# Retention in a Trainium2 layer kernel: a chunked recurrence in place of the quadratic form, with the gate projection inside its forward pass

**Profile.** The page is one execution under the profiler, slowest core; times in us unless marked ns, Lnnn a source line. Parts: engine busy times, 40 slices in busy tenths (PEclk is TensorE's granted clock), DMA queues, the critical chain, the costliest instruction groups (busy, mean ns, idle before and its releaser), DMA issues.

```text
span 4027.9 us, 49014 instructions; the slowest of 8 cores (4001.4 to 4027.9 us)
## 1 busy us (share of the span) xinstructions
PE 2515.2 (62%) x15552; PEld 1579.3 (39%) x15552; DVE 1737.8 (43%) x2966; ACT 1341.8 (33%) x3063; POOL 515.8 (13%) x526
## 2 busy tenths in 40 slices
PE   7358679688688536556366363663646635394974
PEld 7335354263263325334153251532524424142431
DVE  0432524415425365564654646656466465010111
ACT  0233242341331325344263352543525435111121
POOL 0020120111201011010110111101101011303213
PEclk9579899899899757767577686776867767697997
DMA  4320110210200100101001000010000000414113
GB/s 134 105 76 17 52 56 6 65 38 11 80 11 17 54 6 6 37 1 33 10 1 42 1 26 17 1 43 1 22 21 1 27 1 28 150 63 146 63 56 133
DMA packets 143692, 166.85 MB, mean 41 GB/s; under 512 B 5072, under 2 KB 128464, under 8 KB 143312
## 3 DMA queue, kind: packets, MB, share of 16 engines
q1 hardware_dynamic: 138960, 146.94, 11.9%
q0 software_dynamic: 4480, 16.78, 1.1%
HBM read 138.54 MB, written 25.17 MB: 41 GB/s over the span
## 4 chain that ended last, share of the span: by engine, by line
PE 43%; DVE 24%; ACT 12%; issue 10%; DMA 5%; POOL 3%; DVEq 1%; ACTq 0%; SPq 0%; POOLq 0%
DVE s_acc L776 8%; PE ps_all L617 7%; PE ps_all L505 6%; PE ps_all L1047 6%; ACT s_Dec L913 5%; PE ps_all L899 4%; PE ps_all L741 3%; PE ps_all L600 3%; DVE s_S L858 3%; PE ps_all L1054 3%; PE ps_all L439 2%; PE ps_all L288 2%; PE ps_all L760 2%; DMA s_xF<-x 2%; PE ps_all L797 1%
## 5 line engine op out<-in xcount | busy, mean ns | idle before, releaser
L606 DVE TENSOR_TENSOR s_M<-ps_all,s_Th 128x512 bf16<-128x512 f32 x320 | 216.0, 689 | 438.9 <-PE ps_all L600 438.8
L913 ACT ACTIVATE s_Dec<-ps_all,s_nacum 128x128 f32<-128x128 f32 x1024 | 372.8, 366 | 96.0 <-PE ps_all L903 10.3
L856 PE MATMUL ps_all<-s_raw,s_B_tm 128*128 128x256 bf16 x272 | 98.5, 374 | 411.4 <-POOL s_raw L841 275.8
L617 PE MATMUL ps_all<-s_Vt,s_M 128*128 128x512 bf16 x1280 | 336.5, 391 | 27.4 <-DVE s_M L606 15.3
L899 PEld LDWEIGHTS ps_all<-s_ssdc,s_a 128*128 128x128 f32 x2048 | 339.7, 234 | 16.7
L776 DVE SCALAR_TENSOR_TENSOR s_acc<-s_raw,s_vecs,s_acc 128x2308 f32<-128x2308 f32 x128 | 335.6, 2622 | 14.0 <-DVE s_acc L776 0.9
L899 PE MATMUL ps_all<-s_ssdc,s_a 128*128 128x128 f32 x2048 | 337.3, 319 | 0.0
L1047 PE MATMUL ps_all<-s_yblk,s_wA 128*128 128x512 bf16 x1024 | 235.2, 383 | 133.3 <-DMA s_yblk<-yrT_scr 79.0
L760 PE MATMUL ps_all<-s_hT,s_wbfS 128*128 128x512 bf16 (+1 forms) x1216 | 277.3, 393 | 27.3 <-ACT s_wbfS L225 27.3
L505 PE MATMUL ps_all<-s_wbfR,s_hT 128*128 128x256 bf16 x2176 | 248.1, 277 | 44.8 <-ACT s_wbfR L225 29.5
L505 PEld LDWEIGHTS ps_all<-s_wbfR,s_hT 128*128 128x128 bf16 x2176 | 214.7, 99 | 78.3 <-issue 51.0
(11 more groups left out here) (155 smaller groups left out, 4267.4 us busy)
## 6 DMA issues: line engine op xcount, KB each, us to landing
s_wstR<-w_in SPq DMA_DIRECT2D x24, 1024.0 KB, 5.5
s_wstS<-w_in SPq DMA_DIRECT2D x32, 512.0 KB, 3.9
s_wst<-w_mod SPq DMA_DIRECT2D x12, 1024.0 KB, 5.2
s_dl<-dlt SPq DMA_DIRECT2D x32, 280.0 KB, 3.0
s_xt<-x SPq DMA_DIRECT2D x16, 512.0 KB, 3.7
yrT_scr<-s_yT POOLq DMA_DIRECT2D x16, 512.0 KB, 3.4
s_wstS<-w_in SPq DMA_DIRECT2D x8, 1024.0 KB, 5.2
ysT_scr<-s_ysT POOLq DMA_DIRECT2D x8, 1024.0 KB, 6.7
```

Of the source, the lines that this page charges most:

```text
L606: P.op("vector", lambda e, pss=pss, Mv=Mv, x0=x0: e.tensor_tensor(out=Mv[:], in0=pss[:], in1=Th[:, x0:x0 + 512], op=ALU.mult), reads=[pssb ...
L617: ins = e.matmul(psy[qt][:], lhsT=Mv[:, qt * 128:(qt + 1) * 128], rhs=Vt[:, kt, :], start=(ki == 0), stop=(ki == nk - 1))
L856: P.op("tensor", lambda e, d=d, t=t, bi=bi: e.matmul(bank(bi)[:, 0:256], lhsT=B_tm[:, t, :], rhs=xw_all[:, d, t, :], start=True, stop=True ...
L913: P.op("scalar", lambda e, Dec=Dec, d=d, r=r, q=q, t=t, sbk=sbk: e.activation(out=Dec[:, d, r, :], in_=bank(sbk[d])[:, r * 128:(r + 1) * 1 ...
```

**Starting point.**

| what | value |
|---|---|
| median of 3 runs | 4035.08 us (4027.17 to 4113.29) |
| the profiled execution, its own time | listed only by its span; the fastest of the 3 runs is 4027.17 us |
| its span in the profile (slowest core) | 4027.9 us |
| TensorE matmul busy | 2515.2 us (62%), 15552 instructions |
| VectorE busy | 1737.8 us (43%) |
| ScalarE busy | 1341.8 us (33%) |
| GpSimd busy | 515.8 us (13%) |
| mean TensorE clock granted to the cores | 0.789 to 0.795 |

**Computes.**

```python
def bidir_scan(q_c, k_c, v_c, a_c, q_l, k_l, v_l, a_l):
    # context scans alone per direction; each latent scan starts from that direction's final context state
    yc_f, sc_f = chunk_scan(q_c, k_c, v_c[0], a_c[0], s0, True)      # h_t = exp(a) h_{t-1} + k_t v_t^T, y_t = q_t h_t
    yl_f, _    = chunk_scan(q_l, k_l, v_l[0], a_l[0], sc_f, True)
    yc_b, sc_b = chunk_scan(flip(q_c), flip(k_c), flip(v_c[1]), flip(a_c[1]), s0, False)
    yl_b, _    = chunk_scan(flip(q_l), flip(k_l), flip(v_l[1]), flip(a_l[1]), sc_b, False)
    return yc_f + flip(yc_b), yl_f + flip(yl_b)
...
    log_gamma = jax.nn.log_sigmoid(p['ret_decay'])
    rq_l, rk_l, rv_l, ra_l = retention_inputs(q_l, k_l, v_l, log_gamma, rope)   # q / 16, rope on q and k
    yr_c, yr_l = bidir_scan(rq_c, rk_c, rv_c, ra_c, rq_l, rk_l, rv_l, ra_l)
...
    yr = ((yr - mu) * lax.rsqrt(var + EPS)).reshape(b, L, RET_V) * p['ret_gn_w']   # mean and variance over a head's 512
    o_ret = (yr * jax.nn.silu(g_ret)) @ p['w_ret_o']
```

**Modification.** Each head's retention now works in chunks of 256 tokens. A state of 256x512 for each direction is kept in fp32 in SBUF, and a bf16 copy of it is the matmul operand. Behind the K and Q projections, a backward pass goes from the context through chunks 7 to 0: it projects V of a chunk with 512-column matmuls, transposes K, scales it by decay columns for both directions, and updates the backward state, whose copies for all chunks are kept. The forward pass goes through chunks 0 to 7: it makes the 256x256 score block of the chunk itself, multiplies by a 128x512 mask, scales Q by decay rows for both directions, updates the forward state, and adds the three products (scores with V, Q with either state) in one PSUM bank for each 128 tokens. The gate is projected chunk by chunk in this pass, and group norm, gate and transposes follow chunk by chunk. Masks and decay factors of all heads are computed once at the start of the phase. The blocks of K and Q projection keep their instructions; their PSUM ring has 6 banks in place of 5, and K and Q weights of the next head are loaded during the forward pass.

```diff
-            Gs = sb("Gs", [128, 16, 512], BF16, ph)
-            Th = sb("Th", [128, STRIP], F32, ph)
...
+            wK = sb("wK", [128, 8, 256], BF16, ph)
+            wQ = sb("wQ", [128, 8, 256], BF16, ph)
+            wV = sb("wV", [128, 8, 512], BF16, ph)
+            wGt = sb("wGt", [128, 8, 512], BF16, ph)
+            wKb, wQb = Buf("wK"), Buf("wQ")
+            wVb, wGtb = [Buf("wV0"), Buf("wV1")], [Buf("wG0"), Buf("wG1")]
+            Th = sb("Th", [128, 4, 512], F32, ph)
+            rowfb = sb("rowfb", [128, 4, 2, 256], F32, ph)
+            wcol = sb("wcol", [128, 4, 4], F32, ph)
+            gC = sb("gC", [128, 8], F32, ph)
+            Kf = sb("Kf", [128, 8, 2, 256], BF16, ph)
+            kfb = [Buf("kf") for _ in range(8)]
+            Kb_ring = Ring([sb("Kb%d" % i, [128, 2, 256], BF16, ph) for i in range(2)], "Kb")
+            Sb = sb("Sb", [128, 8, 1024], BF16, ph)
+            sbb = [Buf("Sb") for _ in range(8)]
+            Sf_ring = Ring([sb("Sf%d" % i, [128, 1024], BF16, ph) for i in range(2)], "Sf")
+            S32 = [sb("S32_%d" % i, [128, 1024], F32, ph) for i in range(2)]
+            s32b = [Buf("S32f"), Buf("S32b")]
+            M_ring = Ring([sb("M%d" % i, [128, 512], BF16, ph) for i in range(2)], "M")
+            Qs_ring = Ring([sb("Qs%d" % i, [128, 2, 2, 256], BF16, ph) for i in range(2)], "Qs")
+            xsb_ring = Ring([sb("xsb%d" % i, [128, 512], BF16, ph) for i in range(2)], "xsb")
...
+            kq_ring = bank_ring([0, 1, 2, 3, 4, 5])
+            v_ring = bank_ring([2, 3, 4, 5])
+            g_ring = bank_ring([4, 5])
+            psU = bank(0, 2)
+            psUb = pbR[0:2]
+            pst = bank(7).bitcast(BF16)
...
+            load_kq(0)
+                lb = lg[:, 4 + h:5 + h]
+                lf = lg[:, h:h + 1]
+                P.op("scalar", lambda e, h=h, lb=lb: e.activation(out=Th[:, h, :], in_=retc[:, 0:512], func=AF.Identity, scale=lb), reads=[rcb], writes=[tabb])
+                P.op("vector", lambda e, h=h: e.scalar_tensor_tensor(out=Th[:, h, :], in0=retc[:, 0:512], scalar=nlg[:, h:h + 1], in1=Th[:, h, :],
+                                                                    op0=ALU.mult, op1=ALU.max), reads=[rcb, tabb], writes=[tabb])
+                P.op("scalar", lambda e, h=h: e.activation(out=Th[:, h, :], in_=Th[:, h, :], func=AF.Exp, scale=-1.0), reads=[tabb], writes=[tabb])
+                for d, sc in ((0, lf), (1, lb)):
+                    P.op("scalar", lambda e, h=h, d=d, sc=sc: e.activation(out=rowfb[:, h, d, :], in_=retc[:, 512 + d * 256:512 + (d + 1) * 256], func=AF.Exp, scale=sc),
+                         reads=[rcb], writes=[tabb])
+                    P.op("scalar", lambda e, h=h, d=d, sc=sc: e.activation(out=wcol[:, h, d * 2:d * 2 + 2], in_=rex4[:, d * 2:d * 2 + 2], func=AF.Exp, scale=sc),
+                         reads=[rcb], writes=[tabb])
+            P.op("scalar", lambda e: e.activation(out=gC[:], in_=lg[:], func=AF.Exp, scale=256.0), writes=[tabb])
...
+            def proj512(ring, wt, wbufs, t):
+                psp, pspb = ring.next()
+                def mmp(e):
+                    ins = None
+                    for kc in range(8):
+                        ins = e.matmul(psp[:], lhsT=hT[:, kc, t * 128:(t + 1) * 128], rhs=wt[:, kc, :], start=(kc == 0), stop=(kc == 7))
+                    return ins
+                P.op("tensor", mmp, reads=wbufs, writes=[pspb])
+                return psp, pspb
+            def state_step(d, first, lhs, lhsb, c, copy_to, copyb, h):
+                ts = tiles(c)
+                def mmu(e):
+                    ins = None
+                    for dk in range(2):
+                        for jt in range(2):
+                            ins = e.matmul(psU[:, dk * 512:(dk + 1) * 512], lhsT=lhs[:, jt, dk * 128:(dk + 1) * 128], rhs=Vt[:, ts[jt], :],
+                                           start=(jt == 0), stop=(jt == 1))
+                    return ins
+                P.op("tensor", mmu, reads=[lhsb, vtb[ts[0]], vtb[ts[1]]], writes=psUb)
+                g = gC[:, d * 4 + h:d * 4 + h + 1]
+                if first:
+                    P.op("vector", lambda e: e.tensor_copy(out=S32[d][:], in_=psU), reads=psUb, writes=[s32b[d]])
+                else:
+                    P.op("vector", lambda e: e.scalar_tensor_tensor(out=S32[d][:], in0=S32[d][:], scalar=g, in1=psU, op0=ALU.mult, op1=ALU.add),
+                         reads=psUb + [s32b[d], tabb], writes=[s32b[d]])
+                P.op("scalar", lambda e: e.activation(out=copy_to, in_=S32[d][:], func=AF.Copy), reads=[s32b[d]], writes=[copyb])
...
+                order = [-1] + list(range(7, -1, -1))
+                def vproj(c):
+                    for t in tiles(c):
+                        psp, pspb = proj512(v_ring, wV, wVb, t)
+                        P.op("scalar", lambda e, psp=psp, t=t: e.activation(out=Vt[:, t, :], in_=psp[:], func=AF.Copy), reads=[pspb], writes=[vtb[t]])
+                def ktm(c):
+                    ts = tiles(c)
+                    def tr4(e):
+                        ins = None
+                        for jt in range(2):
+                            for dc in range(2):
+                                o = jt * 256 + dc * 128
+                                ins = e.transpose(pst[:, o:o + 128], KT[:, dc, ts[jt] * 128:(ts[jt] + 1) * 128], identb[:])
+                        return ins
+                    P.op("tensor", tr4, reads=[kbuf(c)], writes=[pbR[7]])
+                    kb, kbb = Kb_ring.next()
+                    if c != 0:
+                        for jt in range(2):
+                            P.op("vector", lambda e, jt=jt: e.tensor_scalar(out=kb[:, jt, :], in0=pst[:, jt * 256:(jt + 1) * 256],
+                                                                           scalar1=wcol[:, h, 2 + jt:3 + jt], scalar2=None, op0=ALU.mult),
+                                 reads=[pbR[7], tabb], writes=[kbb])
+                    if c != 7:
+                        for jt in range(2):
+                            P.op("scalar", lambda e, jt=jt: e.activation(out=Kf[:, c + 1, jt, :], in_=pst[:, jt * 256:(jt + 1) * 256], func=AF.Copy,
+                                                                        scale=wcol[:, h, jt:jt + 1]), reads=[pbR[7], tabb], writes=[kfb[c + 1]])
+                    return kb, kbb
+                vproj(-1)
+                hnd = ktm(-1)
+                kq_stage2(*kq_pending)
+                Sf_next = Sf_ring.next()
+                for i, c in enumerate(order):
+                    if i + 1 < len(order):
+                        nx = order[i + 1]
+                        vproj(nx)
+                        nhnd = ktm(nx)
+                    if i == 2 or i == 4:
+                        load_half(4096 + h * 512, wGt, wGtb, i // 2 - 1)
+                    if c != 0:
+                        dest = 7 if c < 0 else c - 1
+                        state_step(1, c < 0, hnd[0], hnd[1], c, Sb[:, dest, :], sbb[dest], h)
+                    if c < 0:
+                        state_step(0, True, Kf[:, 0, :, :], kfb[0], c, Sf_next[0][:], Sf_next[1], h)
+                    hnd = nhnd
+                def scores(c):
+                    ts = tiles(c)
+                    pss = bank(6)
+                    def mms(e):
+                        ins = None
+                        for jt in range(2):
+                            for dc in range(2):
+                                ins = e.matmul(pss[:, jt * 256:(jt + 1) * 256], lhsT=KT[:, dc, ts[jt] * 128:(ts[jt] + 1) * 128],
+                                               rhs=QT[:, dc, c * 256:(c + 1) * 256], start=(dc == 0), stop=(dc == 1))
+                        return ins
+                    P.op("tensor", mms, reads=[kbuf(c), qtb[c]], writes=[pbR[6]])
+                    M, Mb = M_ring.next()
+                    P.op("vector", lambda e: e.tensor_tensor(out=M[:], in0=pss[:], in1=Th[:, h, :], op=ALU.mult), reads=[pbR[6], tabb], writes=[Mb])
+                    Qs, Qsb = Qs_ring.next()
+                    for d in range(2):
+                        P.op("gpsimd", lambda e, d=d: e.tensor_tensor(
+                            out=Qs[:, d, :, :], in0=QT[:, :, c * 256:(c + 1) * 256],
+                            in1=rowfb[:, h, d, :].unsqueeze(1).broadcast_to([128, 2, 256]), op=ALU.mult), reads=[qtb[c], tabb], writes=[Qsb])
+                    return M, Mb, Qs, Qsb
+                def gproj(c):
+                    out = []
+                    for t in tiles(c):
+                        psp, pspb = proj512(g_ring, wGt, wGtb, t)
+                        gs, gsb = gs_ring.next()
+                        P.op("scalar", lambda e, psp=psp, gs=gs: e.activation(out=gs[:], in_=psp[:], func=AF.Silu), reads=[pspb], writes=[gsb])
+                        out.append((gs, gsb))
+                    return out
+                def yout(c, M, Mb, Qs, Qsb, Sfv, Sfb):
+                    ts = tiles(c)
+                    sl = (c % 2) * 2
```

(144 more changed lines are left out.)

161 lines of the change are left out of this document (46 added, 115 removed).

**Predicted.** The prediction took TensorE to bound the retention phase: 44 + 45 + 74 + 12 = 175 us a head against 270, so 95 x 4 = 380 us less, 3650 us. Range 3570 to 3750 us.

**Effect.** New time over old: 0.8932, so faster.

| what | before | after |
|---|---|---|
| median of 6 runs | 4074.18 us (4027.17 to 4117.99) | 3641.74 us (3594.90 to 3747.33) |
| ratio, 95% interval | 1 | 0.8932 (0.8908 to 0.8956) |
| profiled execution: its time, its span | span 4027.9 us | 3602.66 us, span 3601.3 us |
| `phase_R` on TensorE, first K matmul to the next phase | 239.3 to 1326.7, 1087 us (1082 to 1087 us on the 8 cores) | 223.1 to 915.3, 692 us (691 to 693 us on the 8 cores) |

In some executions of any kernel here the cores of a die get a lower TensorE clock; the medians contain such runs, the ratio does not, and the profile of after that is shown is a second one, taken without it. 0.8932 of 4031 us (the median of before in the last comparison) is 3600 us, 430 us less. The kernel was predicted at 3650 us.

The account below looks back on a forecast made before the run.

Parts of the forecast that it names:

- 0.217 us for each: Query blocks before: price of a 512-column matmul on TensorE, from 18 score and 36 value matmuls passing in 11.7 us.
- The sum: Retention phase, per head: 44 + 45 + 74 + 12 = 175 us against 270, so 380 us less over four heads.
- the forward pass with its edge: Retention after the change: 9.2 us a chunk, 74 us a head, and 12 us for the edges.
- The 270 us of a head before: Retention before: K and Q 44.5 us, V and gate 74.7, query blocks 129.5, edge some 20; about 270 a head.
- TensorE bounds the forward pass: Forward chunks: matmuls 6.9 us, about 8 with half-width scores and transposes; VectorE beneath TensorE; 9.2 us taken a chunk.
- VectorE's part: Forward chunks: mask product, state, statistics and copy come to about 5 us a chunk, beneath TensorE.
- The V and gate projections give nothing: V and gate projections: they keep their columns, 0.114 us per 256, and give no gain.
- the gate covers the wait for the banks: Forward chunks: the gate projection covers the wait for statistics before the PSUM banks come free; no separate size.
- The end of a head: Retention before, end of each head: an edge of some 20 us within about 270 us a head.
- The strongest way to the other side: Forward chunks: the chain empties TensorE, clock falls to 0.71, 21 us a chunk, 378 us returned, 4030 us; no separate chance.

**Why the prediction was right, and where it was off.**

**The main cause is that the quadratic form's columns are gone.** A head's query blocks had 480 matmuls of 512 columns; the scores aside, the chunks have 160 in their place. With 320 a head put back as repeated state products, the changed kernel ran at 0.9579 of the kernel before instead of 0.8932, which returned 261 of the 430 us (212 to 311 by the intervals). In the retention phase alone, on cores at the same clock, they returned 257 of the 395 us by which it had become shorter. TensorE was the bound in the query blocks, so each matmul went at its full price: the kernel before with 168 of them a head left out ran at 0.964, 145 us less, and its retention phase was 151 us shorter, where the prediction's 0.217 us for each gives 146.

**The sum.** It took 44 us for K and Q, 45 for the backward pass, 74 for the eight chunks and 12 for the edge: 175 us a head, against 270. The profile after has 43.2, 44.4, 69.6 (8 x 8.7) and 7.0: 164.2, against 273.3. The term that was mis-sized most is the forward pass with its edge, 86 us where 76.6 were measured; a chunk was put at 9.2 us, half a microsecond too long. So a middle head is 109 us shorter instead of 95. That the four heads together came to 395 us, close to the predicted 380, is in part luck: the first head gives 23 us back, as TensorE waits there for ScalarE's weight casts and tables, and the last 18, as the kernel before has no next mask at its end; the prediction had neither. The 270 us of a head before were read off rows of the first and the last head, and two errors nearly cancel in them: the V and gate stage is counted from the last start of a K or Q matmul (1099.0 us, it begins at 1102.6), and the edge of the last head is 23 us and not 20.

The rest of the 430 us lies outside the sum. The phase starts 16 us earlier: TensorE's first wait in it is 13.5 us instead of 30.8. What follows the phase took 2691 to 2704 us on the eight cores before and 2678 to 2690 after, some 15 us less with the same code; the cause of that is open.

**"TensorE bounds the forward pass" was wrong by a little.** TensorE waits 0.7 to 0.8 us before the outputs of a chunk, 28.0 us in all, for the chain statistics, square root, gate, normalization, release of the banks. A chunk's matmuls alone would need 7.9 us (8.7 less the wait); the chain makes it 8.7. The prediction priced VectorE's part at 5 us a chunk, and it took 4.6 (36.5 in eight chunks). It gave ScalarE's part no price, and that is 6.8 us (54.2 in eight), of which 2.6 are two loads of activation tables, as square root and silu alternate.

**"The V and gate projections give nothing" was wrong as an account of the gain.** The gate's columns are the same, but their place is worth a third of the gain. With the same matmuls in a stage ahead of the forward pass the kernel ran at 0.9294 instead of 0.8932, 146 us slower: they then cost their own time (97 us by count), and a chunk without them takes 10.3 us, longer than the 8.7 us with them (45 us over 28 chunks). The prediction said that the gate covers the wait for the banks, and the cover is what was shown: the wait grew from 28.0 to 123.9 us. Without the cover the clock falls as well, which the prediction had only as a rival. The sum came out near, since it had the gate in the chunk.

**The end of a head** was put at 20 us, without a cause. It had one: the copies of the last outputs stood behind the next head's mask on ScalarE. With one mask for all heads the kernel before ran at 0.9842, 64 us less over three head ends, and TensorE's wait at the end of the first head fell from 26.1 to 7.3 us. The change removes this by computing its small masks once.

The parts measured so come to 261 + 146 + 64 = 471 us, more than the 430: they were measured in different kernels and overlap, and the change has costs of its own. How they divide exactly is open.

**The strongest way to the other side** was that the chain of a chunk empties TensorE, its clock falls to the 0.71 that a stretch of the kernel before had, and a chunk takes 21 us. It did not happen in the changed kernel, whose clock over the second head's forward pass was 0.97. The mechanism is real and the size was wrong: with the gate's matmuls moved out of the chunk, a chunk took 10.3 us, and the clock over 42 us of such chunks was 0.80.

**What to carry to other kernels.**

Count the columns that a new algorithm takes off the engine that bounds the stage, and price them by the start-to-start time of such matmuls in the trace: leaving 168 of them a head out of the kernel before took 145 us away (102 to 189 by the interval, 151 in the phase itself) where 146 were expected. Where a recurrence brings a chain through several engines in each step, put independent matmuls between a step's outputs and the next step's: here the gate's cost less than nothing, as the phase took 740 us without them and 692 with them. And look in each engine's queue for work of the next iteration that is issued ahead of the last copies of this one, here 64 us at three head ends; the releaser that the profile names at the end of the chain does not show it.

**What the runs showed of the hardware.**

Leaving 448 matmuls of the gate projection out made the kernel slower: the retention phase took 740 us in place of 692. With these matmuls in a stage ahead of the forward pass, TensorE had no matmul for 4.1 us before the outputs of a chunk. The granted clock was 1.00 when the outputs began and 0.50, the lower of the two levels (1.2 and 2.4 GHz), some 2 us later, where matmuls of 512 columns started every 0.427 to 0.43 us instead of 0.215. These are a microsecond of that stretch, 42 us of such chunks, with a clock of 0.80, and 60 us of the changed kernel, with 1.00:

```profile
413.00:414.00 1.00, 1.00 (x3) 0.30 (x2) 0.86 (x2) 1.00 (x1) 1.00 (x2) 0.50 0.00 0
```

```profile
395.00:437.00 42.00, 24.16 (x110) 10.91 (x109) 16.69 (x35) 25.40 (x32) 20.16 (x19) 0.80 0.25 77
```

```profile
340.00:400.00 60.00, 53.02 (x285) 25.83 (x288) 30.95 (x61) 46.32 (x57) 31.40 (x29) 1.00 0.20 58
```

The Trainium skill, "TensorE: Matmul & The Clock Gate", section "Wait — 56ns, not 53.3ns?", gives 426.7 ns and 215.7 ns between the starts of 512-column matmuls at the two levels (1.2 and 2.4 GHz); the trace agrees with both.

A table load of ScalarE took 1.283 us (mean of 64), and the next activation started 0.01 to 0.02 us behind it. The Trainium skill, "ScalarE: Activation LUTs", section "What ACT_TABLE_LOAD costs", has the same 1283 ns for the load but some 2.66 us for a switch with the drain; in this chain the second part does not show, and the measurement decides.
